# The value half of a ConvGLU up-projection with tokens as the fixed operand, and a deeper lag of the down-projection

### What does this kernel compute?

```python
x = layer_norm(DEEPNORM_ALPHA * x + mix, ln1_g[l], ln1_b[l])          # x1, 512 tokens x 1024
u = jnp.einsum('bsd,df->bsf', x, w_up[l])                             # 1024 -> 2 x 2816
u_gate, u_val = jnp.split(u, 2, axis=-1)
a = jax.nn.gelu(causal_depthwise_conv(u_gate, w_conv[l], b_conv[l]), approximate=False) * u_val
ffn = jnp.einsum('bsf,fd->bsd', a, w_down[l])                         # 2816 -> 1024
x = layer_norm(DEEPNORM_ALPHA * x + ffn, ln2_g[l], ln2_b[l])
```

### What was edited?

The values of features 0 to 15 (two groups of 8 blocks) are computed with the operands exchanged: `x1_parts` (high and low part of x1, 64 tokens each) is fixed, and a block of 128 rows x 1024 value columns of w_up, split into high and low, moves, in four matmuls of 512 columns; eight such "rows" blocks make a group. The 128 x 1024 sum is copied out of PSUM by ScalarE and VectorE (half each), and eight products with `fold` (two stacked identities) add the two halves and turn the result to feature-major. The downs follow eight steps behind instead of four. `w_hi` has seven slots instead of four from this stage on, seven rows blocks are split ahead of the stage, and GpSimd makes the low parts of all rows blocks and of six downs; VectorE keeps the other sixteen downs. Features 16 to 21 keep the old "val" product, with three PSUM banks instead of two. The stream of blocks is reordered accordingly; its length is unchanged.

```diff
-LAG = 4
-A_SLOTS = 7
-LAG_END = 6
+A_SLOTS = 8
+G_SLOTS = 10
+GROUP = 8
+N_ROWS = 2 * GROUP
+DOWNS = {f: [f - GROUP] for f in range(GROUP, 2 * GROUP)}
+DOWNS.update({16: [8, 9], 17: [10, 11], 18: [12, 13], 19: [14, 15], 20: [16], 21: [17]})
+END_DOWNS = ((18, 19), (20, 21))
...
-FFN = []
-for _f in range(FB):
-    FFN += [("gate", _f), ("val", _f)]
-    if LAG <= _f < FB - LAG_END + LAG:
-        FFN.append(("down", _f - LAG))
-FFN += [("down", _f) for _f in range(FB - LAG_END, FB)]
+FFN = [("gate", 0)]
+for _f in range(1, FB):
+    FFN.append(("gate", _f))
+    if _f < GROUP:
+        FFN.append(("rows", _f - 1))
+    if _f == GROUP - 1:
+        FFN.append(("rows", _f))
+    if GROUP <= _f < 2 * GROUP:
+        FFN.append(("rows", _f))
+    if _f >= N_ROWS:
+        FFN.append(("val", _f))
+    FFN += [("down", _d) for _d in DOWNS.get(_f, ())]
+FFN += [("down", _f) for _pair in END_DOWNS for _f in _pair]
...
-HI_SLOTS = 4
-
-SPLIT = list(range(KB)) + [N_F] + [n_key(u) for u in range(UNITS)] + [N_UP["down", f] for f in range(FB)]
+HI_SLOTS, LATE_HI_SLOTS = 4, 3
+
+EARLY_HIGHS = [("rows", r) for r in range(GROUP - 1)]
+HIGHS = {5: [("rows", 7)], 6: [("rows", 8)]}
+HIGHS.update({f: [("rows", f + 2), ("down", f - 7)] for f in range(7, 14)})
+HIGHS.update({14: [("down", 7)], 15: [("down", 8), ("down", 9)], 16: [("down", 10), ("down", 11)],
+              17: [("down", 12), ("down", 13)], 18: [("down", 14), ("down", 15)], 19: [("down", 16)],
+              20: [("down", 17), ("down", 18)], 21: [("down", 19), ("down", 20), ("down", 21)]})
+POOL_DOWNS = (9, 11, 13, 15, 17, 19)
+ACTIVATES = {f: [f - GROUP] for f in range(GROUP, 2 * GROUP)}
+ACTIVATES.update({16: [8, 9, 10], 17: [11, 12, 13], 18: [14, 15, 16], 19: [17], 20: [18], 21: [19, 20, 21]})
+LOWS = {7: [0], 8: [1], 9: [2], 10: [3], 11: [4], 12: [5], 13: [6], 14: [7], 15: [8], 16: [10], 17: [12], 18: [14],
+        19: [16], 20: [18]}
+END_LOWS = (20, 21)
...
+POOL_LOWS = [n for n in SPLIT if n not in [N_UP["down", f] for f in range(FB) if f not in POOL_DOWNS]]
+POOL_INDEX = {n: i for i, n in enumerate(POOL_LOWS)}
+DVE_INDEX = {n: i for i, n in enumerate(n for n in SPLIT if n not in POOL_INDEX)}
...
+            for block_ in EARLY_HIGHS:
+                high(N_UP[block_])
...
+            for h in range(2):
+                ks = slice(4 * h, 4 * h + 4)
+                act.wait_ge(x1_ready, 4 * h + 4)
+                nc.scalar.activation(x1_parts[:, ks, 0:MAIN], x1T[:, ks, HALO:NQ], ACT.Copy).then_inc(x1_high, 1)
+
+            def rows_copy(g):
+
+                act.wait_ge(rows_half, g + 1)
+                if g > 0:
+                    act.wait_ge(folded, g)
+                nc.scalar.activation(row_values[:, 0:512], bank(ROWS_BANK), ACT.Copy).then_inc(rows_out[0], 1)
...
                 act.wait_ge(cv_done, f + 1)
-                if f >= 2:
-
-                    act.wait_ge(act_ready, f - 1)
-                nc.scalar.activation(gelu[:, f % 2, :], conv[:, f % 2, :], ACT.Gelu).then_inc(gelu_done, 1)
-                if f >= LAG - 1:
-                    high(N_UP["down", f - LAG + 1])
-            for f in range(FB - LAG + 1, FB):
-                high(N_UP["down", f])
+                if f >= G_SLOTS:
+
+                    act.wait_ge(act_ready, f - G_SLOTS + 1)
+                nc.scalar.activation(gelu[:, f % G_SLOTS, :], conv[:, f % 2, :], ACT.Gelu).then_inc(gelu_done, 1)
+                if f % GROUP == GROUP - 1 and f < N_ROWS:
+                    rows_copy(f // GROUP)
+                for block_ in HIGHS.get(f, ()):
+                    high(N_UP[block_])
...
+            def x1_low(h):
+
+                ks = slice(4 * h, 4 * h + 4)
+                dve.wait_ge(x1_high, h + 1)
+                nc.vector.tensor_tensor(x1_parts[:, ks, MAIN:2 * MAIN], x1T[:, ks, HALO:NQ], plain(x1_parts[:, ks, 0:MAIN]),
+                                        ALU.subtract).then_inc(x1_split, 1)
...
+                if f < N_ROWS:
+                    dve.wait_ge(folded, f // GROUP + 1)
+                    values = bank(FOLD_BANK + f // GROUP)[:, MAIN * (f % GROUP):MAIN * (f % GROUP + 1)]
+                else:
+                    used(dve, N_UP["val", f])
+                    values = bank(VAL_BANKS[(f - N_ROWS) % 3])[:, 0:MAIN]
+                nc.vector.tensor_tensor(a_raw[:, j, :], values, gelu[:, f % G_SLOTS, :],
                                         ALU.mult).then_inc(act_ready, 1)
...
-                    activate(f - 1)
-                if f >= LAG - 1:
-                    down_low(f - LAG + 1)
-            activate(FB - 1)
-            for f in range(FB - LAG + 1, FB):
-                down_low(f)
+                if f == 0:
+                    x1_low(1)
+                for d in ACTIVATES.get(f, ()):
+                    activate(d)
+                if f % GROUP == GROUP - 1 and f < N_ROWS:
+                    rows_copy(f // GROUP)
+                for d in LOWS.get(f, ()):
+                    down_low(d)
+            for d in END_LOWS:
+                down_low(d)
...
+            def rows_up(r):
+
+                n, g, k = N_UP["rows", r], r // GROUP, r % GROUP
+                pe.wait_ge(x1_split, k // 4 + 1)
+                split_ready(n)
+                for h in range(2):
+                    cs, out_ = slice(512 * h, 512 * (h + 1)), bank(ROWS_BANK + h)
+                    product(out_, x1_parts[:, k, :], hi_of(n, cs), start=k == 0)
+                    last = product(out_, x1_parts[:, k, :], low(n)[:, cs], stop=k == KB - 1)
+                    if h == 1:
+                        last.then_inc(block_done, 1)
+                    elif k == KB - 1:
+                        last.then_inc(rows_half, 1)
+
+            def fold_group(g):
+
+                for e in range(2):
+                    pe.wait_ge(rows_out[e], g + 1)
+                for i in range(GROUP):
+                    last = block_product(bank(FOLD_BANK + g)[:, MAIN * i:MAIN * (i + 1)], row_values[:, P * i:P * (i + 1)],
+                                         fold[:], i == 0, True)
+                last.then_inc(folded, 1)
...
+            for kind, f in FFN[:-len(END_DOWNS) * 2]:
+                {"gate": gate_up, "rows": rows_up, "val": values_up, "down": down}[kind](f)
+                if kind == "gate" and f in (GROUP, 2 * GROUP):
+                    fold_group(f // GROUP - 1)
                 if kind == "down" and f == 0:
                     residual()
 
-            for fs in (range(FB - LAG_END, FB - 2), range(FB - 2, FB)):
+            for fs in END_DOWNS:
...
+        if kind == "rows":
+            g, b = f // GROUP, f % GROUP
+            stream.append(w_up[P * b:P * (b + 1), D_FF + 1024 * g:D_FF + 1024 * (g + 1)])
+            continue
```

More of the change, by code:

```diff
@@ L113, with high_places @@
 SLOT, PRIOR, ROUND = places()
-HI_SLOTS = 4
-SPLIT = list(range(KB)) + [N_F] + [n_key(u) for u in range(UNITS)] + [N_UP["down", f] for f in range(FB)]
-SPLIT_INDEX = {n: j for j, n in enumerate(SPLIT)}
+HI_SLOTS, LATE_HI_SLOTS = 4, 3
[11 more added lines that the diff above has]
+END_LOWS = (20, 21)
+SPLIT = list(range(KB)) + [N_F] + [n_key(u) for u in range(UNITS)]
+N_EARLY_SPLIT = len(SPLIT)
+SPLIT += [N_UP[block] for block in EARLY_HIGHS]
+for _f in range(FB):
+    SPLIT += [N_UP[block] for block in HIGHS.get(_f, ())]
+SPLIT_INDEX = {n: j for j, n in enumerate(SPLIT)}
+assert len(SPLIT) == N_EARLY_SPLIT + N_ROWS + FB
+POOL_LOWS = [n for n in SPLIT if n not in [N_UP["down", f] for f in range(FB) if f not in POOL_DOWNS]]
+POOL_INDEX = {n: i for i, n in enumerate(POOL_LOWS)}
+DVE_INDEX = {n: i for i, n in enumerate(n for n in SPLIT if n not in POOL_INDEX)}
+def high_places():
+    queue, held, slots, prior = list(range(HI_SLOTS)), {}, [], []
+    for j, n in enumerate(SPLIT):
+        if j == N_EARLY_SPLIT:
+            queue = queue + list(range(HI_SLOTS, HI_SLOTS + LATE_HI_SLOTS))
+        slot = queue.pop(0)
+        queue.append(slot)
+        slots.append(slot)
+        prior.append(held.get(slot))
+        held[slot] = n
+    return slots, prior
+HI_SLOT, HI_PRIOR = high_places()
 JOBS = []
@@ L157 @@
 START_FILL, NORM_FILL, FILL_BANK = 10, 15, 0
-GATE_BANK, VAL_BANK, DOWN_BANK = 0, 2, 4
+GATE_BANK, ROWS_BANK, DOWN_BANK, FOLD_BANK = 0, 2, 4, 6
+VAL_BANKS = (2, 3, 6)
 def layer(nc, xT, x_own, x_rows, w_stream, cols, rows, ident_in, masks, out):
@@ L210, in layer @@
     assert top == h_at + 4096 * H_SLOTS
+    pt_at = top
     pT = new("pT", [P, 2, SB, NQ])
@@ L213, in layer @@
     oT = new("oT", [P, KB, NQ])
+    assert top - pt_at == 4 * NQ * (2 * SB + NG + KB)
     q_low_sel = new("q_low_sel", [P, N_FORGET, NQ], f32r)
@@ L217, in layer @@
     sb_mask = new("sb_mask", [P, SEQ])
+    assert top >= pt_at + 4096 * LATE_HI_SLOTS
+    w_hi_late = at("w_hi_late", [P, LATE_HI_SLOTS, 1024], f32r, pt_at)
     ident = new("ident", [P, P])
+    fold = new("fold", [P, MAIN])
     alpha_i = new("alpha_i", [P, P])
@@ L238, in layer @@
     top = heads_at
+    rows_at = top
     r_rows = new("r_rows", [P, D_MODEL])
```

(83 more changed lines are left out.)

### What does the profiler show before the change?

One profiled execution on the slowest core, in us unless ns is written; L12 is line 12 of the kernel. 1 busy time (PEld: TensorE's weight loads), 2 busy tenths in 40 slices (PEclk: granted clock), 3 DMA queues, 4 the chain that ended last, 5 costly groups with the idle time before them and its releaser, 6 DMA issues.

```text
span 271.2 us, 7599 instructions; the slowest of 8 cores (263.2 to 271.2 us)
## 1 busy us (share of the span) xinstructions
PE 249.4 (92%) x3224; PEld 195.6 (72%) x3225; DVE 175.0 (65%) x368; ACT 111.6 (41%) x173; POOL 41.4 (15%) x21
## 2 busy tenths in 40 slices
PE   8999999998999999999998599888999999999560
PEld 3788888787777888788887433587988888888340
DVE  1327962588879879797687901754466666667565
ACT  3427421134662573553257400333244443444361
POOL 0557945500033006003000000000000000000000
PEclk9999999999999999999999999996888888888775
DMA  6999999999995494948668999999999998993001
GB/s 160 292 293 333 336 342 298 247 339 297 333 315 153 169 269 162 306 176 254 198 194 224 293 275 308 251 274 347 330 319 334 330 338 297 301 369 128 1 2 39
DMA packets 20169, 69.35 MB, mean 256 GB/s; under 512 B 2273, under 2 KB 2529, under 8 KB 20135
## 3 DMA queue, kind: packets, MB, share of 16 engines
q1 hardware_dynamic: 20135, 68.86, 80.8%
HBM read 68.58 MB, written 0.26 MB: 254 GB/s over the span
## 4 chain that ended last, share of the span: by engine, by line
PE 77%; DVE 12%; ACT 4%; issue 3%; DMA 2%; SPq 0%; DVEq 0%; ACTq 0%
PE ps L833 75%; PE ps L972 2%; DMA ring<-w_stream_in 2%; DVE ring_lo L770 2%; ACT w_hi L416 1%; DVE sb_t L686 1%; DVE k_parts L653 1%; DVE r_parts L741 1%; DVE bn_parts L811 1%; DVE k_sums L597 1%; DVE y L809 0%; DVE r_rows L738 0%; DVE sb_t L689 0%; DVE sb_z L664 0%; DVE f_low L589 0%
## 5 line engine op out<-in xcount | busy, mean ns | idle before, releaser
L400 POOL TENSOR_TENSOR ring_lo<-ring,w_hi 128x1024 fp32r<-128x1024 f32 x16 | 39.9, 2512 | 86.7 <-ACT w_hi L416 79.5
L416 ACT ACTIVATE w_hi<-ring 128x1024 fp32r<-128x1024 f32 x31 | 32.2, 1049 | 24.0 <-PE ps L833 17.7
L833 PEld LDWEIGHTS ps<-x1T,ring 128*64 128x64 f32 x960 | 33.6, 153 | 6.5 <-issue 6.5
L833 PE MATMUL ps<-x1T,ring 128*64 128x66 f32 (+1 forms) x960 | 35.5, 240 | 2.2 <-issue 2.2
L833 PE MATMUL ps<-x_hi,w_hi 128*128 128x512 f32 x72 | 29.0, 403 | 0.0
L833 PE MATMUL ps<-x_lo,w_hi 128*128 128x512 f32 x72 | 28.1, 391 | 0.0
L770 DVE TENSOR_TENSOR ring_lo<-ring,w_hi 128x1024 fp32r<-128x1024 f32 x16 | 19.5, 1225 | 11.6 <-ACT w_hi L416 11.6
L550 DVE TENSOR_TENSOR x_lo<-x_raw,x_hi 128x512 fp32r<-128x512 f32 x8 | 16.0, 2027 | 16.5 <-ACT x_hi L421 16.5
L833 PE MATMUL ps<-w_hi,a_parts 128*128 128x512 f32 x44 | 22.2, 505 | 3.8 <-DVE ring_lo L770 3.8
L833 PE MATMUL ps<-own,ring 128*64 128x66 f32 x768 | 25.6, 222 | 0.0
L833 PEld LDWEIGHTS ps<-own,ring 128*64 128x64 f32 x768 | 23.9, 137 | 1.7 <-issue 1.7
(11 more groups left out here) (126 smaller groups left out, 384.9 us busy)
## 6 DMA issues: line engine op xcount, KB each, us to landing
ring<-w_stream_in SPq DMA_DIRECT2D x102, 512.0 KB, 6.5
ring_x<-w_stream_in SPq DMA_DIRECT2D x16, 512.0 KB, 6.6
x_raw<-xT_in SPq DMA_DIRECT2D x8, 256.0 KB, 12.7
ring_h<-w_stream_in SPq DMA_DIRECT2D x4, 512.0 KB, 7.0
ring<-w_stream_in SPq DMA_DIRECT2D x2, 256.0 KB, 4.4
vb_row<-rows_in SPq DMA_DIRECT2D x1, 512.0 KB, 12.2
ln_rows<-rows_in SPq DMA_DIRECT2D x2, 256.0 KB, 9.6
own<-x_own_in SPq DMA_DIRECT2D x1, 264.0 KB, 16.7
```

The source lines that it names most:

```text
L400: nc.gpsimd.tensor_tensor(low(n), raw(n), plain(w_hi[:, j % HI_SLOTS, :]), ALU.subtract).then_inc(lo_ready, 1)
L416: nc.scalar.activation(w_hi[:, j % HI_SLOTS, :], raw(n), ACT.Copy).then_inc(hi_ready, 1)
L833: return nc.tensor.matmul(out_, lhs, rhs, start=start, stop=stop, skip_group_check=True)
```

### How fast was the old version?

| | us |
|---|---|
| time before, median of 3 | 271.6 |
| the profiled execution's own time | 273.01 |
| its span (core 6, the slowest) | 271.2 |
| spans of the eight cores | 263.2 to 271.2 |
| PE / PEld / DVE / ACT / POOL busy, core 6 | 249.4 / 195.6 / 175.0 / 111.6 / 41.4 |

### Faster or slower?

The edit cost 7.3% of the run time.

The changed kernel took 291.86 us (median of 4 runs, 291.07 to 295.48), the kernel before 271.27 on the same chip: 1.0728 times as long, with an interval of 1.0681 to 1.0774. (The ratio is taken from the fast runs of both kernels, which leaves out the slow one of 295.48 us.) All eight cores take longer, 286.6 to 289.3 us each, where they lay between 263.2 and 271.2.

What follows compares the result with a forecast made beforehand. The prediction took TensorE to bound the slowest core, at 3.59 us a step, with GpSimd collisions lengthening seven steps. It summed 271.6 + 14 (collisions) − 5 (end) to about 280 and predicted 279 us, range 267 to 286.

Steps and rivals of the forecast that it cites:

- TensorE gains nothing in the steady state: In the feed-forward stage: a rows block takes TensorE about 1.20 us, like a value block; the folds add a little.
- The two engines exclude each other for a whole instruction: In steps 7 to 13: VectorE's low of the down waits for GpSimd's 2.41 us subtraction, making 5.6 us a step.
- This costs 2.0 us in each of seven steps, 14 us: Steps 7 to 13: 5.6 us a step against TensorE's 3.59, on the path, so 7 x 2.0 = 14 us lost.
- Later steps keep TensorE's pace or lose a little: Steps after 13: with less GpSimd work they stay at TensorE's pace or lose a little; no separate size given.
- Nothing ahead of the stage was in the sum: Ahead of the feed-forward stage: the forecast's sum, 271.6 + 14 − 5, held no term for this part.
- The end gives back some 5 us: At the end: seven slots and earlier splits return TensorE's 3.8 us wait and about a microsecond more.

### Why the prediction had the direction and the cause right, and the size wrong

The main cause of the measured loss is that GpSimd's subtractions hold up those operations of VectorE that work from SBUF alone: its subtractions of two SBUF tiles and its casts. With GpSimd's 22 subtractions of the feed-forward stage replaced by fills with zero, which read nothing (the low parts are left out), and all else left as changed, the kernel took 1.0012 times the kernel before (0.996 to 1.0063) instead of 1.0728; with three fills for each subtraction, which kept GpSimd busy for longer than the subtraction (2.97 us against 2.39), 1.0222. In the steps from f = 9 to 14 VectorE's low of a down (the subtraction that makes its low part) lasted 2.58 us beside a subtraction of GpSimd and 1.23 beside a fill. The Trainium skill, SBUF — State Buffer, section Who interferes with whom, states the rule behind it: a VectorE instruction with two SBUF inputs contends with a GpSimd instruction that reads SBUF, not with one that only writes it; its section SBUF: two separate sides adds that whichever starts first keeps the other out for its whole length. The traces agree: beside GpSimd's subtraction VectorE's low ended 1.09 us after GpSimd's, though alone it takes 1.23; beside fills it kept its 1.23 us; and when it was released first it kept them too. The forecast was 279 us, 267 to 286; measured were 291.86. Point by point:

- *TensorE gains nothing in the steady state, since a rows block costs what a value block did.* It gained nothing, and lost a little: at a granted clock of 1.00 and without downs, core 6 took 1.87 us from gelu to gelu with a value block (178.67 to 180.54 before) and 2.22 with a rows block (187.33 to 189.55 after), TensorE busy throughout. The equal busy times, 249.4 us before and 250.9 after, hide this, as the clock of core 6 in the stage was 0.81 before and 0.89 from 200 to 245 us after.
- *The two engines exclude each other for a whole instruction, and a step takes 5.6 us, as the taps wait behind VectorE's low.* It held: 5.3 us, by the chain that was described. Where only ScalarE's two copies changed places, so that VectorE's subtraction came first, the step fell to 4.24 us and the ratio to 1.0471.
- *This costs 2.0 us in each of seven steps, 14 us.* Mis-sized. The 2.0 us were counted against TensorE's 3.59 us, but without GpSimd's reads the step is 4.10: two copies, a low and two taps in series are longer than TensorE's work. From gelu 7 to gelu 14 the changed kernel took 40.5 us and the one with single fills 31.1, so GpSimd cost 9.4 us there. That this stretch took 15.4 us more than before, close to the 14, is luck: the other 6.0 us (31.1 against 25.1) came with the new order.
- *Later steps keep TensorE's pace or lose a little.* This step failed. From gelu 14 to gelu 21 the changed kernel took 35.45 us and the one with fills 29.26: 6.2 us, two thirds of what it was in the seven steps before. GpSimd makes the low parts of five downs there, and VectorE has up to three products to cast and split and a low to do in a step. After the last gelu another 2.1 us went (17.2 against 15.1): one cast of VectorE was held for 2.31 us, and TensorE waited 3.47 us for GpSimd's low of down 19 (1.78 with fills).
- *Nothing ahead of the stage was in the sum.* It should have been: on core 6 the stage began 5.2 us later. Of these, 0.7 us were there before the first collision. GpSimd's early subtractions, released by the seven early copies, hit two operations of VectorE that make `mT`, the operand of the last long product ahead of the stage (the out product); each took 2.1 us instead of 0.43. The first, 1.7 us longer, delayed the out product; the second is not seen to delay anything. The other 2.8 us are a longer out product (16.7 us instead of 13.9): its granted clock was 0.50 from 157 to 163 us, with a weight load every 0.85 us instead of 0.43. What lowers the clock stays open: core 5 of the same run kept 1.00 and 13.9 us beside the same collision, and with only the early subtractions turned into fills one core had 17.8 us. On the mean of the eight cores the stage began 3.2 us later than before (180.0 against 176.8), and on one other chip 2.8 us later with the early subtractions (and the two copies exchanged in the stage) than with three fills for each (187.6 against 184.8), so about 3 us go with the early subtractions.
- *The end gives back some 5 us.* With fills it did: 20.1 us after the last gelu before, 15.1 then. In the changed kernel 2.9 us were left, for the reason named above.

In the prediction's own terms, on core 6: it had −5 for the end and +14 for the collisions, 9 together. Measured were −4.8 for the stage without GpSimd's reads (89.6 us against 94.4), +17.7 for GpSimd in it (107.3 against 89.6), and +5.2 ahead of it, 18.1 together. The −4.8 rests on core 6, whose clock was 0.81 before: cores 0 to 5, at 0.96 to 1.00, took 86.6 to 89.1 us for this part before, less than the 89.5 to 91.1 of the cores with fills, so the new order by itself gained nothing over a core at full clock. Of the 17.7, fills that last longer than the subtraction brought 3 to 5 back (93.0 to 94.4 us on cores 4 to 7, at a mean granted clock of 0.95; 92.7 to 95.8 on the others, at 0.93), so 13 to 14 are the reads; the rest goes with the length of GpSimd's work, and in part with its writes, since fills hold VectorE's casts too (last section). The fills ran on other chips than the changed kernel, but the length of a step from f = 9 to 14 agreed within 0.1 us on all eight cores of each.

The range was too low because the sum priced the collision only where the two releases were seen to be one copy apart, and not at every place where GpSimd was given work.

### What carries over to other kernels?

An idle GpSimd is not free help: before giving it work that reads SBUF, list every VectorE operation on the path, over the whole time for which GpSimd will be busy, that reads two SBUF tiles or copies from SBUF to SBUF, and price each at up to one GpSimd instruction. Here VectorE did all the work alone in 1.0196 times the time of the kernel before, where sharing it took 1.0728. If it must be shared, let the operation on the path be released first: in seven steps one swap of two copies took the ratio from 1.0728 to 1.0471.

### What did the runs show of the hardware that was not expected?

A GpSimd fill lets VectorE's two-tile subtraction through (1.23 us), but not every operation: in the kernel with three fills a cast from SBUF to SBUF, 0.195 us by the median, lasted 0.88 us beside a fill of two times 0.95 (timeline, core 6), and ended at 261.61, about where the first fill did (260.61 + 0.95).

```profile
260.61 1.96 POOL L470 MEMSET ring_lo<- 128x1024 f32 x2 [0.98 <-ACT w_hi L494]
260.73 0.88 DVE L901 CAST a_parts<-a_raw 128x64 fp32r<-128x64 f32 x1
261.64 0.22 DVE L903 TENSOR_TENSOR a_parts<-a_raw,a_parts 128x64 fp32r<-128x64 f32 x1
```

Taps and products that take one input from PSUM were not held by a subtraction: in the four profiled kernels where GpSimd subtracted in the stage no tap took over 0.31 us and no product over 0.23, on any core. In the kernel with the copies swapped the taps ran in 0.60 us (223.91 to 224.51) inside GpSimd's 222.37 to 224.83. The lengths that VectorE shows are, for the operations that are held, no measure of its load: 193.0 us busy after, 170.8 with single fills, for the same 367 instructions.
